# One transformer step: block products in one feed-forward stage only, single tiles in the three others, and the streamed modulation moved to other tiles

## The diff under test

Only stage (1, 1) keeps its block products; the other three run all up tiles one by one, and the sums of activations are formed for stage (1, 1) alone, on later steps. The streamed modulation weights are taken at single up tiles, at all down tiles of part a, and at some of parts c and d, not at those of part b. The row sums may now follow single up tiles too. The down part's start takes one block less of its second tile ahead of the wait for the last gated block.

```diff
@@ -42,7 +42,8 @@
 GRID_W, ROPE_BASE = 64, 10000.0
 QUARTER, QUAD = D_MODEL // 4, 32
 EARLY = 2
-TURN_STEPS = {1: 0, 3: 1, 5: 2, 7: 3}
+TURNED = ((1, 1),)
+TURN_STEPS = {1: 0, 4: 1, 7: 2, 10: 3}
 BEHIND = 3
 HS = 64
 LEVELS = 6
@@ -174,7 +175,8 @@
 
     def single(layer, name):
 
-        return name[3] == "a" or (layer, name) == (0, "up0b")
+        at = (layer, int(name[2]))
+        return at not in TURNED or name[3] in ("a" if at == TURNED[-1] else "ab")
 
     tile0, blk0, free0, x0, tile_cols = {}, {}, {}, {}, []
     tiles = blks = xs = 0
@@ -545,10 +547,14 @@
                 late0[layer, name] = lates
                 lates += blocks if after_norm(layer, name) else 0
 
+        def turned_in(layer, j):
+
+            return (layer, j) in TURNED
+
         def turns_after(layer, j, part):
 
             at = PARTS.index(part)
-            return single(layer, f"up{j}{part}") and not single(layer, f"up{j}{PARTS[at + 1]}")
+            return part != PARTS[-1] and single(layer, f"up{j}{part}") and not single(layer, f"up{j}{PARTS[at + 1]}")
 
         def run_tiles(layer, j):
 
@@ -568,15 +574,14 @@
         for run in ((0, 0), (0, 1), (1, 0)):
             for n, step in enumerate(run_tiles(*run)):
                 layer, name, t = step
-                if name[:4] == "down" and md_waiting and md_waiting[0][2] + 2 <= n:
+                side = name[:4] == "down" or single(layer, name) and t % 2 and (name[3] != "a" or not turned_in(*run) and t > 1)
+                if side and md_waiting and md_waiting[0][2] + 2 <= n:
                     md_sums[step] = md_waiting.pop(0)[:2]
                 up, part = name[:2] == "up", name[3 if name[:2] == "up" else 5]
-                if run == (0, 0):
-                    want = int(not up or single(layer, name) or part == "c" and t < 10)
-                elif up:
-                    want = int(single(layer, name) and t not in TURN_STEPS)
+                if up:
+                    want = int(single(layer, name) and not (turned_in(*run) and part == "a" and t in (1, 7)))
                 else:
-                    want = int(part != "a" or t not in (2, 5))
+                    want = int(part == "a" or part == "c" and t < 6 or part == "d" and t in (1, 4))
                 for _ in range(want):
                     if md_a < (MD_LATE if run == (0, 0) else MD_ALL):
                         assert md_a % DB or not [g for g, _, _ in md_waiting if g == md_a // DB - 2], step
@@ -584,7 +589,7 @@
                         md_step[md_a] = step
                         md_a += 1
                         if md_a % DB == 0:
-                            back = n if name[:4] == "down" else n - 1
+                            back = n
                             md_waiting += [(md_a // DB - 1, cond, back) for cond in range(2)]
             md_waiting = [(g, cond, -2) for g, cond, _ in md_waiting]
         assert md_a == MD_ALL and not md_waiting
@@ -2194,11 +2199,12 @@
 
                     for u in range(2):
                         begin(0, u)
-                        for k in range(k_blocks - 1):
+                        for k in range(k_blocks - 1 - u):
                             block(u, k)
                     pe.wait_ge(gated_ready, last_k)
                     for u in range(2):
-                        mm = block(u, k_blocks - 1)
+                        for k in range(k_blocks - 1 - u, k_blocks):
+                            mm = block(u, k)
                         summed = md_sums.get((layer, name, u))
                         if summed is not None:
                             mm = sums_over_rows(*summed, md_out((b0 + u) % SETS))
@@ -2363,7 +2369,7 @@
                             if q is not None:
                                 pe.wait_ge(joined, 7 * q + 1)
                             linear(layer, f"down{j // 2}{part}", DB, f, g_hi, g_lo, gated + 2, behind=q)
-                        run += 1
+                        run += turned_in(layer, j // 2)
                     elif layer == 0:
                         linear(layer, "ret", RET_BLOCKS, DB, h_hi, h_lo, ready=ready, root=root)
                         pe.wait_ge(loaded, 16 * 4)
@@ -2513,7 +2519,7 @@
                                .then_inc(silu_ready, 1)
                     else:
                         gated_high(g0, t // 2)
-                    if name[3] == "a" and t in TURN_STEPS:
+                    if turned_in(layer, int(name[2])) and name[3] == "a" and t in TURN_STEPS:
                         high_turns(run, TURN_STEPS[t])
 
                 pairs = runs[layer, name]
@@ -2807,6 +2813,7 @@
                     f = t // 2
                     dve.wait_ge(tiles_done, SPLITS + n0 + t + 1)
                     ahead_low(dve, n0 + t + SPLITS, summed)
+                    modulate(layer, name, t // 4, t % 4, b0)
                     if late:
                         rooted_tile(layer, name, t // 4, t % 4, b0, (pv if t % 2 else sv)[:, EDGE:EDGE + NT])
                     if t % 2:
@@ -2901,7 +2908,6 @@
             def residual(layer, name, gate, q=None, run=None):
 
                 b0, n0, xn = blk0[layer, name], tile0[layer, name], x0[layer, name]
-                defer = (layer, name) == (0, "down0a")
                 parts(layer, name)
 
                 def one(i, u, split_ahead):
@@ -2909,12 +2915,6 @@
                     split_ahead()
                     if name[:4] == "down":
                         modulate(layer, name, i, u, b0)
-                    if defer and u == 0 and i == 0:
-                        return
-                    if defer and u == 1 and i == 0:
-                        finish_groups(0, 2, 3)
-                        added(0, 0)
-                        stream(layer, name, 0, 0)
                     added(i, u)
                     if name[:4] == "down":
                         stream(layer, name, i, u)
@@ -2958,8 +2958,11 @@
                         free_tiles(0, DB)
                         first_norm()
                     if j != 1:
+                        first = layer == j == 0
                         for part, f in zip(PARTS, PART):
                             up(layer, f"up{j // 2}{part}", 2 * f, run)
+                            if (layer, j, part) == (0, 0, "a"):
+                                finish_groups(0, 2, 3)
                             if part == PARTS[-1] and (layer, j) != (0, 0):
                                 norms[0] += 1
                             if (layer, j, part) == (0, 0, "d"):
@@ -3021,7 +3024,11 @@
                 return pool.tensor_tensor(to, h_hi[:, b, EDGE:EDGE + NT].bitcast(F32),
                                           h_lo[:, b, EDGE:EDGE + NT].bitcast(F32), ALU.add)
 
-            def ffn(layer, j, run, idx):
+            def ffn(layer, j, idx):
+
+                if (layer, j) not in TURNED:
+                    return
+                run = TURNED.index((layer, j))
 
                 pool.wait_ge(h_ready, DB * idx + DB)
                 pool.wait_ge(root_ready, idx + 1)
@@ -3037,7 +3044,7 @@
                     late = after_norm(layer, name)
                     if not pairs:
                         if turns_after(layer, j, part):
-                            pool.wait_ge(gated_ready, 2 + sum(PART) * run + sum(PART[:PARTS.index(part) + 1]))
+                            pool.wait_ge(gated_ready, 2 + sum(PART) * (run + 4 - len(TURNED)) + sum(PART[:PARTS.index(part) + 1]))
                             for k in range(KEYS):
                                 if k >= 2:
                                     pool.wait_ge(t_formed, 16 * run + 12 + k - 1)
@@ -3053,7 +3060,6 @@
                             pool.tensor_tensor(pv[:, EDGE:EDGE + NT], pv[:, EDGE:EDGE + NT], rs[:, :], ALU.mult)\
                                 .then_inc(rs_applied, 1)
 
-            ffn(0, 0, 0, 0)
             norm(1)
             pool.wait_ge(md_used, 2 + MD_LATE)
             pool.wait_ge(mod_ready, 5)
@@ -3064,9 +3070,9 @@
             pool_rwkv(pool, turn)
             pool.wait_ge(mix_ready, 8)
             norm(2)
-            ffn(0, 1, 1, 2)
+            ffn(0, 1, 2)
             norm(3)
-            ffn(1, 0, 2, 3)
+            ffn(1, 0, 3)
             norm(4)
             pool.wait_ge(md_used, 2 + MD_ALL)
             pool.wait_ge(mod_ready, 8)
@@ -3075,7 +3081,7 @@
             pool_mlstm(pool)
             pool_attention(pool)
             norm(5)
-            ffn(1, 1, 3, 5)
+            ffn(1, 1, 5)
             norm(6)
             pool.wait_ge(saved, 16 * 11)
 
```

## The computation

```python
def modulation(cond, ada_w, ada_b):
    m = jax.nn.silu(cond) @ ada_w + ada_b
    return jnp.split(m[:, None, :], N_MOD, axis=-1)      # N_MOD = 9

def swiglu(h, w1, w2):                                   # D_FF = 2816
    gate, up = jnp.split(h @ w1, 2, axis=-1)
    return (jax.nn.silu(gate) * up) @ w2

    # in layer():
    sh1, sc1, gt1, sh2, sc2, gt2, sh3, sc3, gt3 = modulation(cond, ada_w[l], ada_b[l])
    h = rms_norm(x, norm_g[l, 0]) * (1 + sc1) + sh1
    x = x + 0.5 * gt1 * swiglu(h, ffn_w1[l, 0], ffn_w2[l, 0])
    ...
    h = rms_norm(x, norm_g[l, 2]) * (1 + sc3) + sh3
    x = x + 0.5 * gt3 * swiglu(h, ffn_w1[l, 1], ffn_w2[l, 1])
```

## Where the time went without the edit

| quantity | before |
|---|---|
| median of three runs | 3163.95 us (3158.79 to 3175.89) |
| the profiled execution, own time | 3180.61 us |
| its span in the trace | 3178.8 us |
| TensorE (PE) busy | 2854.0 us, 90% of the span |
| VectorE (DVE) busy | 2172.7 us, 68% |
| ScalarE (ACT) busy | 1079.8 us, 34% |
| GpSimd (POOL) busy | 517.7 us, 16% |
| chain that ended last | TensorE 66%, VectorE 21%, ScalarE 6% |
| mean granted TensorE clock | 0.948 of full speed |

### Its profile

How to read it: one execution, slowest core, us unless ns; L and a number is a source line. 1 busy time by engine, 2 the same in 40 slices (tenths; PEclk the granted TensorE clock), 3 DMA queues, 4 the chain that set the end, 5 groups by cost and what they waited for, 6 DMA issues and landing times.

```text
span 3178.8 us, 58179 instructions
## 1 busy us (share of the span) xinstructions
PE 2854.0 (90%) x24595; PEld 2710.1 (85%) x24595; DVE 2172.7 (68%) x3341; ACT 1079.8 (34%) x1709; POOL 517.7 (16%) x378
## 2 busy tenths in 40 slices
PE   6998998989688879999998999998987779999997
PEld 4998998969677759999998999998986748999997
DVE  4777888336555554898898888988347375567965
ACT  3221323323433323232333323323334254323423
POOL 2101001000265301211212211202001000211212
PEclk9999999969889979999999999999988879999999
DMA  6453332301000012333233333232200201222221
GB/s 218 136 172 118 128 124 93 107 20 53 1 6 7 4 40 88 108 112 126 87 121 118 105 121 113 92 121 93 97 14 14 89 2 34 70 71 87 79 82 67
DMA packets 77309, 265.35 MB, mean 83 GB/s; under 512 B 8800, under 2 KB 8928, under 8 KB 76672
## 3 DMA queue, kind: packets, MB, share of 16 engines
q1 hardware_dynamic: 75456, 251.84, 23.6%
q0 software_dynamic: 1600, 9.87, 0.8%
HBM read 257.87 MB, written 3.81 MB: 82 GB/s over the span
## 4 chain that ended last, share of the span: by engine, by line
PE 66%; DVE 21%; ACT 6%; issue 5%; DMA 1%; POOL 0%; DVEq 0%; ACTq 0%; SPq 0%; POOLq 0%
PE ps L2179 19%; PE ps L2180 18%; PE ps L2255 17%; DVE late_mem L2658 4%; DVE ops L421 2%; DVE ops L468 2%; DVE x L2928 2%; ACT ops L416 1%; PE ps L1124 1%; PE ps L1991 1%; DMA ring<-w_ada 1%; DVE h_lo L2721 1%; ACT h_mem L2046 1%; PE ps L1108 1%; PE ps L1114 1%
## 5 line engine op out<-in xcount | busy, mean ns | idle before, releaser
L421 DVE TENSOR_TENSOR ops<-ring,ops 128x1024 fp32r<-128x1024 f32 (+2 forms) x253 | 281.3, 1112 | 467.3 <-ACT ops L416 439.3
L2179 PE MATMUL ps<-h_hi,ops 128*128 128x322 f32 (+1 forms) x1744 | 537.5, 315 | 40.1 <-DVE ops L421 26.0
L2180 PE MATMUL ps<-h_hi,ops 128*128 128x320 f32 x1744 | 533.5, 313 | 0.0
L2179 PE MATMUL ps<-g_hi,ops 128*128 128x320 f32 x1408 | 432.3, 314 | 46.9 <-DVE ops L421 46.9
L2255 PE MATMUL ps<-h_hi,ops 128*128 128x320 f32 (+1 forms) x1888 | 442.7, 312 | 0.0
L416 ACT ACTIVATE ops<-ring 128x1024 fp32r<-128x1024 f32 (+2 forms) x253 | 232.6, 920 | 598.8 <-PE ps L2180 467.1
L2180 PE MATMUL ps<-g_hi,ops 128*128 128x320 f32 x1408 | 427.0, 310 | 0.0
L2255 PE MATMUL ps<-t_hi,ops 128*128 128x322 f32 (+1 forms) x1416 | 344.6, 319 | 34.5 <-DVE ops L468 34.3
L2179 PEld LDWEIGHTS ps<-h_hi,ops 128*128 128x128 f32 x1744 | 334.0, 192 | 46.8 <-issue 43.9
L2180 PEld LDWEIGHTS ps<-h_hi,ops 128*128 128x128 f32 x1744 | 333.8, 191 | 0.4
L2255 PEld LDWEIGHTS ps<-h_hi,ops 128*128 128x128 f32 x1888 | 324.2, 189 | 0.5 <-DVE ops L468 0.3
(11 more groups left out here) (408 smaller groups left out, 5425.7 us busy)
## 6 DMA issues: line engine op xcount, KB each, us to landing
late_mem<-w_ada SPq DMA_DIRECT2D x128, 512.0 KB, 3.3
ring<-w_up0a SPq DMA_DIRECT2D x44, 512.0 KB, 4.4
ring<-w_up0b SPq DMA_DIRECT2D x44, 512.0 KB, 4.5
ring<-w_up1a SPq DMA_DIRECT2D x44, 512.0 KB, 3.5
ring<-w_up1b SPq DMA_DIRECT2D x44, 512.0 KB, 4.0
ring<-w_mlstm SPq DMA_DIRECT2D x18, 512.0 KB, 3.3
ring<-w_ada SPq DMA_DIRECT2D x16, 512.0 KB, 5.3
ring<-w_out SPq DMA_DIRECT2D x16, 512.0 KB, 3.3
```

Of the source, the lines that this page charges most:

```text
L421: dve.tensor_tensor(w_lo(n, cols), ring[:, r, 0:cols], w_hi(n, cols).bitcast(F32), ALU.subtract).then_inc(split_ready, 1)
L2179: pe.matmul(left, weights, acts[:, k, at_left], start=start, stop=stop)
L2180: mm = pe.matmul(right, weights, acts[:, k, at_right], start=start, stop=stop)
```

## Measured

The kernel now needs 0.8% less time.

The kernel after took 3146.38 us (median of nine runs, 3131.05 to 3154.3), the kernel before in the same nine rounds 3175.89 us (3158.79 to 3185.36). The ratio of the means is 0.992, with a 95% interval of 0.989 to 0.995: faster by 0.8%.

What follows compares the result with a forecast made beforehand. TensorE was taken to set the pace in the feed-forward stages. 76 us of added matmuls, less 34 and 28 us of waits and 20 us of rate, came to about -6 us, for 3157 us, range 3128 to 3190.

Steps and rivals of the forecast that it cites:

- More matmuls, 76 us: First three feed-forward stages: 43 pairs go from 84 matmuls back to 96, at 0.147 us each, adding 76 us on TensorE's path.
- The 34.5 us of waits ahead of the t products: TensorE's wait for VectorE's second operand group; nearly all lies in the changed stages and goes, counted as 34 us saved.
- 20 us from the rate of the block products beside the modulation: Pairs take 0.159 us per matmul against 0.147 in single tiles; lower clock and gaps put at 20 us for three stages.
- 28 us back at the down tiles: Of 46.9 us waited ahead of down products, 28 return: pairs no longer run into down tiles, five-block ones stream less.
- The second reading: Two parts: 231 us in pairs, 232 us in single tiles; matmul savings are lost to VectorE, so about break even.
- The strongest way to slower: Single tiles each streaming modulation keep VectorE late at down tiles; only 34.5 us return, about 3200 us; slower had chance 0.23.

## Looking back

### Why the prediction was right about the tiles and too small about the whole

The prediction was 3157 us, between 3128 and 3190, most likely no change beyond 0.5%. Measured were 3146.38 us, inside the range, and a ratio of 0.992 (0.989 to 0.995), a gain beyond 0.5%, to which I had given 0.35 against 0.42 for no such change. That the time lies near 3157 is in part luck: the sum started from 3163.95 us, a median of three, where nine rounds gave 3175.89 for the same kernel, and it forecast a gain of 6 us where the medians differ by 29.5. The range, 62 us wide, left room for a loss as well as for this gain.

**The main cause.** In the traces the four feed-forward stages together lost 35.9 us, and the three parts of the change, taken one after the other, account for it. With single tiles in place of the block products (and row sums allowed behind them), the stages took 1935.8 us instead of 1939.4: 3.6 us less. With the modulation moved to its new tiles as well they took 1916.5: 19.3 us less. With the new order at the start of the down parts on top, which is the whole change, 1903.5: 13.0 us less. The shares depend somewhat on the order in which the parts are added: the new order put alone into the kernel before gave 9.0 us, the single tiles then 8.5 and the moved modulation 18.4. In either count about half of the gain comes from when the modulation is streamed, and three quarters to nine tenths from that and the one reordered block; the single tiles pay for themselves and provide the up tiles behind which the modulation fits. What TensorE had lost was time in which it waited for VectorE: the waits ahead of the down products fell from 46.9 to 12.0 us, and those ahead of the products of summed activations from 34.5 to 0.0.

- **More matmuls, 76 us: right.** Up parts c and d of the third stage take 85.4 and 71.1 us in single tiles and streamed no modulation; in block products, two tiles together, they take 74.8 and 62.3 in the last stage. Three times 10.6 and five times 8.8 make 76 us.
- **The 34.5 us of waits ahead of the t products, which take the sums of activations, come back: right.** After the change that row shows 0.0.
- **20 us from the rate of the block products beside the modulation: right in size.** Before the change the eight up parts with block products took 51.4 us more than the same parts of the last stage (summed over them, for instance 81.9 against 74.8); less the 34.5 us of waits, 17 us are left.
- **28 us back at the down tiles: the step that failed, a term too small.** The down parts of the three stages gave back 61.1 us. The row of waits of which I expected 28 us back (all four stages) fell by 34.9: from 46.9 to 37.7 us with the single tiles alone, to 25.2 with the modulation moved as well, to 12.0 with the new order on top. That order the sum left out, although it stands in the diff: it is worth 13 us, some 0.9 us at nearly each of the sixteen down parts, since the split of the third tile's weights now starts 6 matmuls earlier against the end of the second tile. What the row does not hold I left out too. The passage to the next stage, its first two up tiles and the norm, gave back 8.7 us. And what follows a wait is not in it: after a pause of 3.01 us some 20 matmuls ran at the granted clock of 0.50, 2.4 us more.
- **The row sums of the modulation were not in the sum, and they only change their place.** Before, all 32 stood at down tiles; after, fourteen follow up tiles of parts b to d and six those of part a. Up b of stage (0, 0), single both before and after, went from 71.0 to 72.5 us with two of them, some 0.75 us each, so by that estimate 15 of the 61.1 us at the down parts are paid again at up tiles.
- **Up parts a, single in both kernels, were not in the sum either.** In three stages they became some 6 us shorter in spite of their six row sums. With block products put back in the third stage alone, and with them the forming of the sums of activations in up a, that part took 81.2 us instead of 76.5.
- **The second reading, that block products and single tiles break even beside the modulation, was right** for the single tiles alone: ratio 1.000 (0.997 to 1.003). To take it for the whole change was the same failed step: it counted nothing for the moved modulation and the new order.
- **The strongest way to slower** was that VectorE would stay late at the down tiles. With the modulation left at its old tiles (the new order kept) the stages took 18.4 us more than after the change, with a ratio to before of 0.997. Even so it was not slower: what was forecast as about 3200 us did not come.
- **What block products lose, they lose to the modulation streamed beside them.** Put back in parts c and d of the third stage alone, where no modulation streams in them, they brought 12.7 us in that stage; put back in the second and third stage, 25.5 us and a ratio to before of 0.986 (0.981 to 0.991). There the up parts c and d of the second stage take 74.7 and 62.2 us, where the kernel before, with the same products but modulation in every down tile around them, took 81.9 and 68.0. (Part b is in single tiles there as well, but the last stage, which has block products in part b and streams nothing, takes 74.8 and 62.3.) So with the new places the single tiles in parts c and d of those two stages are no gain but a cost.

### What to carry to other kernels

When a change has several parts, price each line of the diff by itself: here the part that names the change was worth 3.6 to 8.5 us, a reordered loop 9 to 14 and the moved side work 18 to 19, by the order in which they are counted. Look for side work on an engine that runs ahead of TensorE at short tiles and where that engine also carries a stage's hand-over; here it was worth moving it behind the longest tiles. At the start of a short-tile part, finish the first tile early enough that the next operands are ready when the second one ends (here the wait fell from 1.12 to 0.24 us). An arithmetic saving that seems to be eaten by another engine may only stand next to the wrong side work: move that first, and measure again.

### What was not expected of the hardware

The retention, which no kernel here changes, took 85.2 to 86.6 us between the projections around it in five profiled executions, at a mean granted clock of 0.64 to 0.66, and 67.3 us in three, at 0.87 to 0.90. In all of them the clock goes up and down at first, where TensorE often waits (in the kernel after 0.73 on average, busy for 23.05 of 37.40 us; with the old order put back 0.70, busy for 15.15 of 28.40 us). Then it stays at 0.50 for 41 to 44 us in the five and at 1.00 in the three, although the work is the same. What decides it stays open. The Trainium skill (TensorE: Matmul & The Clock Gate, "What's actually happening") says that the clock has two states, throttled by default and released by activity. The two clocks, 0.50 and 1.00, agree with that, and no run here shows why one stretch keeps to either.
